# Inverse blocks solved by rows in an RWKV scan, the opening of projections, the order of branches in a merge

## The edit

In the RWKV stage blocks of 16 x 16 on the diagonal (levels 0 to 3) are inverted by rows instead of by doubling. The blocks of all 16 heads and directions go through a scratch tensor in memory, so that each of 128 partitions holds one block; VectorE solves row by row; the result goes through memory again and is spread over the block diagonal. Three doubling rounds (levels 4 to 6) remain. The first pair mask has two buffers, and the turns have a new entry i (this base solve). In a projection the rows of the input are loaded tile by tile with the first weights behind tile 0, the weights are split first, ScalarE does the modulation, GpSimd subtracts in halves, and tile m+1 is transposed before the products of tile m. The merge starts with branch 1 (attention), loads the norms of tile 1 ahead of the output weights and applies the first gate's sigmoid early. Semaphores are cleared by ranges at the end of a stage.

```diff
+BASE_LEVELS = 4
+BASE = 1 << BASE_LEVELS
+BLOCKS = P // BASE
...
+            numbers = sorted(s.num for s in self.sems)
+            firsts = [n for n in numbers if n - 1 not in numbers]
+            lasts = [n for n in numbers if n + 1 not in numbers]
+            for first, last in zip(firsts, lasts):
+                self.nc.gpsimd.sem_clear(range(first, last + 1))
...
+                load_x(0)
                 for j in range(n):
                     if j >= 2:
-                        sp.wait_ge(s_low, j - 1)
+                        sp.wait_ge(s_low, 2 * (j - 1))
                     sp.dma_start(w[:, j % 2, :, 0:sizes[j]], w_src[:, starts[j]:starts[j] + sizes[j]]
                                  .rearrange("(k p) n -> p k n", p=P)).then_inc(s_w[j % 2], 16)
+                    if j == 0:
+                        for m in range(1, TILES):
+                            load_x(m)
                     if j >= 2:
                         store(j - 2)
...
+                def turn(m):
+                    pe.wait_ge(s_x[m], 16)
+                    for half in range(2):
+                        i = 2 * m + half
+                        if i >= 2:
+                            pe.wait_ge(s_mod, i - 1)
+                        for q in range(4):
+                            t = pe.transpose(pt[:, half, q * P:(q + 1) * P],
+                                             x[:, m, (4 * half + q) * P:(4 * half + q + 1) * P], ident[:])
+                        t.then_inc(s_t, 1)
+
+                turn(0)
...
+                            if first and not b:
+                                if m + 1 < TILES:
+                                    turn(m + 1)
+                                pe.wait_ge(s_h, 2 * (m + 1))
...
-                        pool.wait_ge(s_high, 4 * g + (2 * b + 2))
                         if not first:
                             pool.wait_ge(s_mm, 2 * TILES * g + TILES * (b - 1))
-                        pool.tensor_tensor(w_low[:, b, :, cols], w[:, b, :, cols], w_high[:, b, :, cols],
-                                           ALU.subtract).then_inc(s_low, 1)
+                        for half in range(2):
+                            blocks = slice(half * KD // 2, (half + 1) * KD // 2)
+                            pool.wait_ge(s_high, 4 * g + (2 * b + half + 1))
+                            pool.tensor_tensor(w_low[:, b, blocks, cols], w[:, b, blocks, cols],
+                                               w_high[:, b, blocks, cols], ALU.subtract).then_inc(s_low, 1)
...
+                def hidden():
+                    for i in range(2 * TILES):
+                        m, half = i // 2, i % 2
+                        dve.wait_ge(s_mod, i + 1)
+                        here = slice(4 * half, 4 * half + 4), slice(m * P, (m + 1) * P)
+                        step(high(hT[:, here[0], here[1]], four_blocks(h[:, half, :]), four_blocks(far[:])))
+                        dve.tensor_tensor(hT_low[:, here[0], here[1]], four_blocks(h[:, half, :]),
+                                          hT[:, here[0], here[1]], ALU.subtract).then_inc(s_h, 1)
+                        dve.wait_ge(s_h, i + 1)
...
+                        if first and not b:
+                            hidden()
...
+                act.wait_ge(s_mc, 1)
+                for i in range(2 * TILES):
+                    m, half = i // 2, i % 2
+                    g = 0 if m == 0 else 1
+                    act.wait_ge(s_t, i + 1)
+                    if i >= 2:
+                        act.wait_ge(s_h, i - 1)
+                    for q in range(4):
+                        k = 4 * half + q
+                        ins = act.activation(h[:, half, q * P:(q + 1) * P], pt[:, half, q * P:(q + 1) * P],
+                                             ACT.Identity, bias=mcols[:, g, 0, k:k + 1], scale=mcols[:, g, 1, k:k + 1])
+                    ins.then_inc(s_mod, 1)
...
+    ORDER = (1, 0, 2, 3)
...
-                for b in range(N_BRANCH):
+                for b in ORDER:
                     sp.dma_start(wb[:, b * CB:(b + 1) * CB, :],
                                  e.w_branch[l, b].rearrange("(c p) d -> p c d", p=P)).then_inc(s_w[b], 16)
+                load_norm(1)
                 sp.dma_start(wo[:], e.w_out[l].rearrange("(k p) d -> p k d", p=P)).then_inc(s_wo, 16)
                 sp.dma_start(gamma[:], e.ln1_g[l].partition_broadcast(P)).then_inc(s_wo, 16)
                 sp.dma_start(beta[:], e.ln1_b[l].partition_broadcast(P)).then_inc(s_wo, 16)
-                load_norm(1)
...
+                    pe.wait_ge(s_y[m % 2], 16 * (m // 2 + 1))
+                    turned = 0
+                    for at, b in enumerate(ORDER):
+                        while turned < (N_BRANCH if m or at else 1):
+                            if turned == 1:
+                                pe.wait_ge(n_gdn, m + 1)
+                                pe.wait_ge(n_rwkv, m + 1)
+                            turn(y[:, m % 2], ORDER[turned], n_t)
+                            n_t += 1
+                            turned += 1
+                            if turned == N_BRANCH:
+                                pe.wait_ge(s_t, n_t)
+                                pe.sem_inc(s_a, 1)
+                        pe.wait_ge(s_tc, n_t)
+                        if m == 0:
                             pe.wait_ge(s_w[b], 16)
-                        for half in range(2):
-                            if n_mm >= 4:
-                                pe.wait_ge(s_used, n_mm - 3)
-                            cols = slice(half * CHUNK, (half + 1) * CHUNK)
-                            depth = CB if kind == "A" else KD
-                            for c in range(depth):
-                                lhs = yT[:, b * CB + c, :] if kind == "A" else mixT[:, c, :]
-                                rhs = wb[:, b * CB + c, cols] if kind == "A" else wo[:, c, cols]
-                                mm = pe.matmul(ps[:, n_mm % 4, :], lhs, rhs, start=(c == 0), stop=(c == depth - 1))
-                            n_mm += 1
-                            mm.then_inc(s_mm, 1)
+                        multiply(lambda c: yT[:, b * CB + c, :], lambda c, cols: wb[:, b * CB + c, cols], CB, n_mm)
...
+                    if m == 0:
+                        act.wait_ge(s_g, 16)
+                        act.activation(gates[:], gates[:], ACT.Sigmoid).then_inc(s_sig, 1)
...
-RW_TURNS = ("ss" + "fss" * 3 + "f" + "s" * 5, "bpbpbpbp")
-
-
-def rwkv_turns(front, pairs, solve, back):
-
-
-    for part in (front(0), pairs(0)):
+RW_TURNS = ("fs" * 4 + "pss", "bi" + "pb" * 2 + "pib")
...
+                def exchange(u):
+                    sp.wait_ge(s.nc, 2 * u + 2)
+                    for b in range(BLOCKS):
+                        here = slice(b * BASE, (b + 1) * BASE)
+                        sp.dma_start(e.NB.rearrange("(n b) (i j) -> b i n j", b=BLOCKS, i=BASE)[b],
+                                     nm2[u % 2][here, :, here]).then_inc(s.nb, 16)
+                    sp.wait_ge(s.nb, 16 * BLOCKS * (u + 1))
+                    for d, dst in enumerate((low, got)):
+                        sp.dma_start(dst[lanes_of(d)].rearrange("p i j -> p (i j)"), e.NB[lanes_of(d), :])\
+                          .then_inc(s.lane, 16)
+                    sp.wait_ge(s.binv, u + 1)
+                    sp.dma_start(e.XB.rearrange("w p c -> p w c"), base_inv[:].rearrange("p w i j -> p w (i j)"))\
+                      .then_inc(s.xb, 16)
+                    sp.wait_ge(s.xb, 16 * (u + 1))
+                    if u:
+                        for d in range(2):
+                            sp.wait_ge(sd[d].xt, (HIGH + 1) * (u - 1) + 1)
+                    for d in range(2):
+                        for k in range(2):
+                            sp.dma_start(small[:, k, 8 * d:8 * d + 8, :],
+                                         e.XB[k ^ d, lanes_of(d), :].rearrange("(n b) (i j) -> (b i) n j", n=8, i=BASE))\
+                              .then_inc(s.small, 16)
...
+                load(1)
+                load_v(1)
+                exchange(0)
                 for u in range(TILES):
+                    if u + 2 < TILES:
+                        load(u + 2)
                     if u + 1 < TILES:
-                        load(u + 1)
+                        exchange(u + 1)
...
-                        if k == 0:
-                            for d in range(2):
-                                step(dve.tensor_copy(of_dir(inv, d), over8(ident[:])))
-                            for d in range(2):
-                                dve.wait_ge(s.nc, 2 * u + d + 1)
-                                dve.copy_predicated(of_dir(inv, d), over8(below[:, 0, 1 - d, :]), of_dir(nm, d))\
-                                   .then_inc(sd[d].x, 1)
                         yield
 
+                def base(u):
+                    by_row, flipped = base_inv[:, 0], base_inv[:, 1]
+                    dve.wait_ge(s.lane, 32 * (u + 1))
```

(129 more changed lines are left out.)

82 lines of the change are left out of this document (32 added, 50 removed).

## What the kernel has to compute

```python
P = split_in(h @ lp['w_in'])               # h: modulated input; one projection for four mixers
y_a = gated_delta_net(P, both directions)  # names shortened here
y_b = attention(P)
y_c = hgrn2(P, both directions)
# RWKV-7, per head, forwards and backwards:
def step(S, xs):
    r_t, w_t, k_t, v_t, kk_t, a_t = xs
    sa = einsum('bhvk,bhk->bhv', S, -kk_t)
    S = S * w_t[:, :, None, :] + sa[..., None] * (kk_t * a_t)[:, :, None, :] \
        + v_t[..., None] * k_t[:, :, None, :]
    return S, einsum('bhvk,bhk->bhv', S, r_t)
proj = einsum('blmc,mcd->blmd', stack([y_a, y_b, y_c, y_d]), lp['w_branch'])
out = sum(sigmoid(P['merge']) * proj, axis=branch) @ lp['w_out']
x = layer_norm(ALPHA * x + gate * out)     # then expert retrieval and a second norm
```

## The kernel as it stood

| what | value |
|---|---|
| time, median of 3 | 9719.1 us |
| profiled execution, time / span | 9733.38 / 9731.6 us |
| TensorE, VectorE, GpSimd, ScalarE busy | 74%, 52%, 39%, 18% of the span |
| RWKV stage, second layer (6690 to 7281 us) | 591 us: TensorE busy 537.00, VectorE 184.14, ScalarE 130.87; granted clock 0.86 |
| merge stage, second layer (7281 to 7620 us) | 339 us: TensorE busy 241.30; granted clock 0.84 |
| expert stage, second layer (7870 to 9731 us) | 1861 us: DMA busy 0.96, 367 GB/s |
| last state update of RWKV / first load of the merge | 7276.64 / 7281.46 us (starts) |
| first projection: first hidden tile operation / first product | 145.87 / 200.0 us (starts) |
| query projection, second layer: the same | 7624.53 us / after the first GpSimd subtraction, which ends at 7678.48 us |
| merge: VectorE idle for the norm loads of tile 1 | 19.58 us, second layer |
| smallest VectorE operation (128 x 8) | 0.17 us |

### Profiler output for the unedited kernel

One profiled execution on the slowest core, in us unless ns is written; L12 is line 12 of the kernel. 1 busy time (PEld: TensorE's weight loads), 2 busy tenths in 40 slices (PEclk: granted clock), 3 DMA queues, 4 the chain that ended last, 5 costly groups with the idle time before them and its releaser, 6 DMA issues. The chain is left out here.

```text
span 9731.6 us, 86153 instructions
## 1 busy us (share of the span) xinstructions
PE 7168.3 (74%) x32042; PEld 4736.7 (49%) x32042; DVE 5011.9 (52%) x7685; ACT 1743.6 (18%) x3270; POOL 3808.6 (39%) x2854
## 2 busy tenths in 40 slices
PE   5989568799761677777669885687987617777676
PEld 2877458799341222222238764587983402222222
DVE  3322757432547666665433226564325475666654
ACT  0012234222100111111100122342222001111111
POOL 0310512100213777777613104121002147777776
PEclk8989779888885999999989897798888859999999
DMA  4322430100425999999943224201014169999999
GB/s 167 117 97 84 164 130 36 44 32 20 177 74 195 368 380 379 380 374 407 358 165 114 95 96 173 102 36 44 32 45 161 71 221 367 372 378 378 369 398 360
DMA packets 637344, 1936.00 MB, mean 199 GB/s; under 512 B 70997, under 2 KB 142037, under 8 KB 632409
## 3 DMA queue, kind: packets, MB, share of 16 engines
q0 software_dynamic: 368640, 1342.34, 36.1%
q1 hardware_dynamic: 268298, 588.32, 16.8%
HBM read 1794.55 MB, written 142.19 MB: 199 GB/s over the span
## 5 line engine op out<-in xcount | busy, mean ns | idle before, releaser
L621 PE MATMUL expert_acc<-expert_row,expert_diag 128*128 128x512 f32 x4864 | 2404.8, 622 | 1181.7 <-DMA expert_row<-in_peer_v,expert_idx 769.6
L739 DVE CUSTOM_DVE_ANT_0 expert_junk<-expert_row,expert_h 128x1024 f32<-128x1024 f32 x1280 | 1560.5, 1226 | 1233.3 <-DMA expert_row<-in_peer_u,expert_idx 1196.2
L621 PEld LDWEIGHTS expert_acc<-expert_row,expert_diag 128*128 128x128 f32 x4864 | 852.3, 193 | 2729.1 <-issue 1388.0
L588 POOL DMA_INDIRECT expert_row<-in_peer_u,expert_idx x1280 | 1421.7, 1111 | 661.7 <-issue 389.6
L588 POOL DMA_INDIRECT expert_row<-in_peer_v,expert_idx x1280 | 1387.4, 1084 | 390.3 <-issue 275.6
L655 ACT ACTIVATE expert_diag<-expert_ident,expert_wt 128x128 f32<-128x128 f32 x1216 | 472.7, 399 | 2381.6 <-PE expert_acc L621 2303.1
L337 POOL TENSOR_TENSOR proj_wl<-proj_w,proj_wh 128x4096 fp32r<-128x4096 f32 (+1 forms) x40 | 354.8, 8870 | 1351.3 <-DVE proj_wh L385 1351.3
L1089 PE MATMUL mcols_ps<-mcols_w,hidden_hT 128*128 128x256 f32 x2560 | 619.3, 397 | 124.6 <-ACT mcols_o L1098 103.6
L314 PE MATMUL proj_ps<-proj_wl,proj_hT 128*128 128x512 f32 (+1 forms) x1600 | 629.7, 394 | 97.3 <-POOL proj_wl L337 97.3
L314 PE MATMUL proj_ps<-proj_wh,proj_hT 128*128 128x512 f32 (+1 forms) x1600 | 629.1, 393 | 0.0
L314 PE MATMUL proj_ps<-proj_wh,proj_hTl 128*128 128x512 f32 (+1 forms) x1600 | 628.6, 393 | 0.0
(11 more groups left out here) (453 smaller groups left out, 10836.2 us busy)
## 6 DMA issues: line engine op xcount, KB each, us to landing
proj_w<-in_w_in SPq DMA_DIRECT2D x30, 2048.0 KB, 9.8
mod_w<-in_w_mod SPq DMA_DIRECT2D x24, 2048.0 KB, 7.7
mcols_w<-in_w_in SPq DMA_DIRECT2D x32, 1024.0 KB, 6.7
scratch_PR<-proj_o SPq DMA_DIRECT2D x30, 1024.0 KB, 5.3
rprep_xs<-scratch_PR SPq DMA_DIRECT2D x30, 928.0 KB, 12.7
gprep_xs<-scratch_PR SPq DMA_DIRECT2D x30, 768.0 KB, 8.5
scratch_RQ<-rprep_res SPq DMA_DIRECT2D x10, 2304.0 KB, 7.9
rw_x<-scratch_RQ SPq DMA_DIRECT2D x40, 512.0 KB, 6.9
```

The lines of the kernel that those rows point to most:

```text
L588: pool.indirect_dma_start(out=slot(kind, n), out_offset=None, in_=e.peer_u if kind == "dot" else e.peer_v, in_offset=bass.IndirectOffsetOn ...
L621: mm = pe.matmul(acc[:, i % 2, c, :], diag[:, done % DIAGS, :], slot("sum", n)[:, c * CHUNK:(c + 1) * CHUNK], start=(k == 0), stop=(k == P ...
L739: dve.tensor_tensor_reduce(junk[:, n % 2], slot("dot", n), h[:, i % 2], 1.0, 0.0, ALU.mult, ALU.add, hid[:, k:k + 1]).then_inc(s.dot, 1)
```

## On the chip

The kernel now needs 3.5% less time.

The changed kernel takes 9379.73 us (median of 4 runs, 9378.11 to 9384.75) against 9727.23 us before in the same comparison (4 runs): ratio 0.9646, 95% interval 0.9631 to 0.9662. That is 348 us, 3.5% faster; 9400 us were forecast.

The account below looks back on a forecast made before the run. Three stages hold the whole core up, the RWKV scan as a chain of engines taking turns. Scan 170 us, projections 120, merge some 15 a layer and clearing 10 make about 330 us saved: 9400 us, range 9270 to 9560.

Parts of the forecast that it names:

- a round costs 8.8 us and that three go: RWKV chunk step of 109.4 us: a doubling round without other work beside it is 8.8 us; three of six go.
- The forecast's other 4 to 8 us per step: RWKV step: first transposition and two mask steps go with three rounds, some 30 to 34 us per step altogether.
- the exchange through memory and the row solve take about 48 us: RWKV step: about 48 us from mask to first round, some 40 us of other work beside it; step about 85 us.
- the two finely cut transfers: RWKV exchange through memory: estimated 10 to 13 us each; at 40 us each the kernel would be slower, about 9930 us.
- The row solve itself: RWKV step on VectorE: 10 to 12 us, from 0.17 us for the smallest operation, rising with the row.
- the first step of a layer costs 30 us more: RWKV stage: the first step has nothing to hide the replacement work behind and costs 30 us more.
- The layer's sum: RWKV stage: a saving of 85 us per layer, 170 us in two layers.
- TensorE sets the pace after the opening and keeps the lead: Projections: first product near 168 us instead of 200, lead kept afterwards; 30 us, four times, 120 us.
- The merge: Merge stage: a gain of some 15 us a layer from loading the norms ahead of the output weights.
- The clearing of semaphores by ranges: Clearing semaphores by ranges: worth 10 us, a guess.

## Afterwards

### Why the prediction was right, and which terms were off

**The main cause is that three of the six doubling rounds of each RWKV step left TensorE's path.** TensorE is busy for 104.4 of the 109.3 us of a step before and for 73.8 of 78.4 us after. With three empty rounds put back behind the row solve the step rose to 105.0 us, 8.9 us per round, the two RWKV stages became 254 us longer, and the whole kernel went from 9379.7 to 9619.5 us. With the RWKV part alone, all else as before, the kernel took 9482.87 against 9724.76 us.

**That a round costs 8.8 us and that three go** was right: 8.2 to 9.1 us measured in three steps. The forecast's other 4 to 8 us per step (the first transposition, two mask steps) came to 4 to 6 us, together with the new order of turns and a granted clock that differed (0.89 before, 0.90 to 0.93 with the empty rounds).

**That the exchange through memory and the row solve take about 48 us from the first mask to the first round, against 40 us of other work that hides them,** is the step that failed, on the safe side. The forecast put 10 to 13 us on each of the two finely cut transfers, an estimate that no row of before supported. They land in 2.5 us at the median; the eight stores take 5.7 us from the first issue to the loads that follow (6602.8 to 6608.5), the four small loads 2.3 us to issue and 2.5 to land. Where nothing hides it, in the first step, it was 27.7 us from the end of the first mask to the first use of the result (6538.2 to 6565.9) and 32.3 us to the end of the four expansions, not 48. In the later steps 16 us are to spare, so a step fell by 30.9 us and not by 24. With exchange and row solve left out altogether the steps in the middle were no shorter (78.6 us). The row solve itself was sized rightly: 10.2 us for 10 to 12.

**That the first step of a layer costs 30 us more** was nearly right: with exchange and row solve left out the stretch up to the first state product was 28.7 and 25.1 us shorter. But the same step also loses its rounds, so that this stretch became 8 us shorter than before in the second layer (129.75 to 121.72 us). The layer's sum there: 8.0 us in the first stretch, 93.0 in three steps, 21.7 in the last one, 122.7 us, where 85 were forecast. The forecast's own terms give 92 rather than 85 (five steps of 24.4 us less 30). The last step fell by 18.0 us only (92.76 to 74.78): its granted clock was 0.93 before and 0.79 after, and in the first layer, at 0.74, it fell by 13.8.

**That TensorE sets the pace after the opening and keeps the lead** failed. The first product does begin early, 33.7 us after the first load of the stage instead of 66.2. Of these 32.6 us (first projection) 17.5 are left at the first product of the second chunk and 15.8 from the third chunk on; the stages are 17 to 19 us shorter, in part by the clearing of semaphores at their end (1.3 us here). VectorE's program puts all five hidden tiles ahead of the second weights, and each hidden tile now waits for a transposition that TensorE issues only in front of the products of the tile before. The split of the second weights began at 196.85 us and ended, held up once by GpSimd, at 210.3; GpSimd needed 4.5 us more; TensorE stood for 12.2 us. Most of the other 3 us of the first chunk are the transpositions of four tiles, which now stand between its products (0.8 us each). The granted clock was 1.00 (2.4 GHz) in the 16 us ahead, 0.65 in the stretch with the gap and 0.92 in the next, both mixes of that level and half of it; the first products after the gap lasted 0.63 us instead of 0.39. With the second weights split between the hidden tiles the 12.2 us became 3.0 and 4.2 us, and the four projections 19 us shorter. In the whole change they gave 72 us where 120 were forecast.

**The merge** was forecast with 15 us a layer and gave 19.3 and 16.7. The norms of tile 1 still keep VectorE waiting, for 12.67 instead of 19.58 us (timeline of VectorE after, second layer):

```profile
7008.61 1.76 DVE L1036 TENSOR_TENSOR merge_o<-merge_o 128x1536 f32<-128x1536 f32 x1 [12.67 <-DMA merge_o<-scratch_OR]
```

About 2 us per layer are the clearing of semaphores at the end of the stage. How much of the rest is due to the attention branch going first and to the early sigmoid was not tried.

**The clearing of semaphores by ranges** was a guess of 10 us, and it was too low. At the end of the first layer's stage with the two other scans, where all engines wait at a barrier until GpSimd has cleared, it looks like this before and after (count, shortest, median and longest in ns, first and last start):

```profile
L78 POOLq EVENT_SEMAPHORE_RANGE_CLEAR  x74: 44/44/44, 1826.6 to 1832.1; - x74
L84 POOLq EVENT_SEMAPHORE_RANGE_CLEAR  x3: 46/221/224, 1815.3 to 1815.7; - x3
```

That is 5.5 us before and 0.5 after. Over all stages 591 clears took 41.5 us and 40 clears take 5.7: 36 us. Some 13 of them lie in the spans of RWKV, projections and merge. The other 23 lie in the stages that the change leaves alone otherwise, which still came out only 1 us shorter: apart from the clearing they were about 22 us longer in this one profile, experts and the two other scans above all. Over the six profiles of this case the experts of one layer took between 1896 and 1933 us.

That the sum came out within 20 us is luck. With the clearing counted by itself, RWKV was 65 us too low, the clearing 26 and the merge 2; the projections were 52 us too high, and the stages left alone happened to take back some 22.

### What to carry to other kernels

Where one engine is busy for 95% of a step, the step is worth its work: count the instructions that leave that engine and price them by its own rows (8.8 us per round forecast, 8.9 measured), and ask of the work that replaces them only whether it fits beside. A detour through memory can be free if it starts early and its result is wanted late; its price then appears once, where the pipeline fills (25 to 29 us per layer here). When the opening of a loop is reordered, follow the slowest helper to the second chunk as well as to the first: a start gained there is lost again if the preparation of chunk 2 still queues behind that of chunk 1. Work between stages, where every engine waits, is on the path however small it is: the clears of some 40 ns each came to 41.5 us, of which 36 went.

### What was not expected of the hardware

Eight stores of 16 KB and four loads of 64 KB, all in 64-byte pieces, land in 2.5 us each at the median (1.5 to 5.2 and 2.1 to 2.8), no slower at the median than a 128 KB store in 256-byte pieces.

VectorE's operation that meets a running GpSimd subtraction is not slowed but held: 2.29 us of work begun at 154.59 us, while GpSimd worked from 152.31 to 158.91 us, ended at 161.06 us, 2.15 us after GpSimd. The Trainium skill (SBUF — State Buffer, "Who interferes with whom") describes this as an exclusive lock on shared ports, held for the whole instruction. This trace agrees: 6.47 us for 2.29, and the 2.15 us after GpSimd lets go are close to the operation's normal 2.29. Cutting GpSimd's subtraction in halves did not shorten the hold-up of the opening: one operation was held for 8.6 us before (10.93 for 2.29), two for 4.2 us each after (6.47 for 2.29, 4.87 for 0.69), and GpSimd's own time for the subtractions rose from 354.8 to 444.8 us.
